# Start addresses of the weight copies modulo 128 bytes in a one-layer decoder trunk

## The chip, the core and the metric

One core of one Trainium2 chip. The metric is device time in microseconds (us) of one execution; it is measured in several runs, whose median is given.

## The reference

One decoder layer on 256 tokens with 2048 features, float32. The parts that matter here are the four matrix products whose weights stream from HBM; attention and convolution between them are shortened.

```python
h = rms_norm(x, norm1_g[l]) * (1.0 + sc1) + sh1
(fq, fk, fv, ff, nq, kc, vc, ksl, vsl, kwn, vwn, ng, ca, cg) = split_in(h @ w_in[l])
...
mixed = jnp.concatenate([o_fox, o_nsa, o_conv], axis=-1)
x = x + g1 * (mixed @ w_out[l])
h = rms_norm(x, norm2_g[l]) * (1.0 + sc2) + sh2
x = x + g2 * (jnp.square(jax.nn.relu(h @ w_mlp1[l])) @ w_mlp2[l])
```

`w_in` is 2048 x 5296, `w_out` 2048 x 2048, `w_mlp1` 2048 x 8192, `w_mlp2` 8192 x 2048. The modulation vectors `sh1` to `g2` come from a product of one vector with a 2048 x 12288 matrix.

## The kernel before, in words

**Precision by two parts.** Each float32 operand of a large product is split into hi (a copy rounded to float32r) and lo (the rest). A product is then three matmuls: hi with hi, hi with lo, lo with hi. ScalarE makes the hi copy of a weight block (`weight_hi`, L893), VectorE the lo copy (`weight_lo`, L1850), TensorE multiplies. The same holds for activations: `act_hi`/`act_lo` (normalized input, interleaved in the tile `act`), `u_hi`/`u_lo` (the squared relu), `fox_*`, `nsa_*`, `conv_*` (mixer outputs).

**Streaming.** Weights come in blocks of 1 MB into four `raw` buffers over SP's queue; each block is two halves of 128 x 1024 values. A half is copied into slot `j % 4` of `w_hi` and `w_lo` (four slots of 4096 bytes a partition each). TensorE's program is a fixed sequence of halves; semaphores `raw_full`, `hi_done`, `lo_done` and `pe_half` pass a half from DMA to ScalarE, VectorE, TensorE and back. The last group has eight slots, of which four are `w_hi`/`w_lo` and four are `end_hi`/`end_lo`, which lie in the region `hold`.

**Which operand is which.** A matmul has a stationary tile (128 x 128, read by a load of its own) and a moving operand (128 rows, up to 512 columns).

- *Feature products* (`feature_rows`, L1275 to L1277): weights stationary, `act` moving, 256 columns. Used for most of the input projection and for the first quarter of the up projection (four groups of eight halves, 24 matmuls a half).
- *Token products* (`token_rows`, L1299 to L1301): activations stationary, weights moving, 512 columns (176 in the tail). Used for the rest of the input projection, the output projection and the down projection, 12 matmuls a half.
- *Merged products* (`merged_rows`, L1285 and L1287): weights stationary; hi meets `act_hi` and `act_lo` side by side (512 columns), lo meets `act_hi` (256). Used for the other three quarters of the up projection, eight pairs a half.
- *Split halves* (`split_half`, L1345 to L1347): in 30 halves of the down projection a scheme with seven products instead of eight, each of three matmuls with 256 columns. Stationary are parts of `u` and the sums `s_hi`/`s_lo`, moving are parts of `w_hi`/`w_lo` and the sums `t_hi`/`t_lo`.

**Where the tensors lie.** Tensors of SBUF are allocated one behind the other; the first 16 KB of a partition are a scratch for DMA descriptors of the POOL queue. From the allocation order follow the start addresses modulo 128 bytes. All offsets inside these tiles that the large products use are multiples of 128 (except in the 176-column tail).

| tensors | used as | start modulo 128 |
|---|---|---|
| `raw`, `w_hi`, `w_lo` | weights | 0 |
| `mod_raw` (`t_hi`, `t_lo` later lie in it), `acc` (`s_hi`, `s_lo` of two sums) | modulation, split sums | 0 |
| `early3` (`s_hi`, `s_lo` of the first sum) | split sums | 32 |
| `arena` (`u_hi`, `u_lo`, `fox_*`, `conv_hi`, `late_raw`, ...) | activations | 32 |
| `hold` (`act`, `nsa_*`, `conv_lo`, `end_hi`, `end_lo`) | activations, last weights | 32 |

**Other work.** VectorE also multiplies the modulation matrix (L1857, L1868, loads `first_raw`, `mod_raw`, `late_raw`), makes softmax and evacuations. The POOL queue issues a few DMAs that add (`conv_b<-conv_q`: eight, each waiting for the one before).

Of the kernel before, what the change touches and what calls it, by code (L numbers as in the profile page):

```python
# [7 lines left out]
P = 128  # L8
# [68 lines left out]
ARENA = 68 * 1024 + 512  # L77
AT_XN = 47 * 1024 - 512

VECTOR_TAPS = [18, 22, 26]  # L80
# [159 lines left out]
def build(nc, x_d, c_d, wmod_d, bcol_d, bmod_d, n1_d, n2_d, fg_d, main_d, tail_d, bf_d, wck_d, wcv_d, pos_d,  # L240
# [7 lines left out]
    with ctx:  # L248
# [57 lines left out]


        arena = sb("arena", [P, ARENA // 4])
        hold = sb("hold", [P, 2 * KT * S])
# [533 lines left out]
        def _(act):  # L843
# [42 lines left out]

            def weight_hi(g, j, width=GW, end=False):

                act.wait_ge(raw_full[j // 2], (g + 1) * 16)
                dst = end_hi[j - 4] if end else w_hi[j % 4]  # L890
                if not end and not (isinstance(g, int) and g == 0 and j < 4):
                    act.wait_ge(pe_half, g * 8 + j - 3)
                A(dst[:, 0:2 * width], block_half(raw, j, width), ACT.Copy).then_inc(hi_done, 1)  # L893

            def split_hi(q, i, j):

                g = q * 8 + (G_MLP + i)
                act.wait_ge(raw_full[j // 2], (g + 1) * 16)
                act.wait_ge(pe_half, g * 8 + j - 3)
                A(w_hi[j % 4][:, HW:4 * HW], block_half(raw, j, GW)[:, HW:4 * HW], ACT.Copy).then_inc(hi_done, 1)  # L900

# [11 lines left out]
            def weight_hi_in(n):  # L913
                weight_hi(n // 8, n % 8, TAIL if n < IN_HALVES and UNITS[HALF_AT[n][0]][0] == TL else GW)

# [225 lines left out]
            last_squares(0)  # L1141
            weight_hi(G_MLP, 0)
            weight_hi(G_MLP, 1)
            first_rows(0)
            weight_hi(G_MLP, 2)
            last_squares(1)
            weight_hi(G_MLP, 3)
            first_rows(1)
# [41 lines left out]
            for n in range(4, 8 * HALVES):  # L1190
# [15 lines left out]
                if n // 8 - 4 in FIRST_SPLIT and n % 8 in SPLIT_HALVES:  # L1206
                    split_hi(0, n // 8, n % 8)
                    combined_hi(0, n // 8, n % 8)
                else:
                    weight_hi(G_MLP + n // 8, n % 8)  # L1210
# [54 lines left out]
        def _(pe):  # L1265
            mm = nc.tensor.matmul

            def feature_rows(par, j, k, kk, begin, end):

                for m in range(4):  # L1270
                    out = pair[par][:, m * S:(m + 1) * S]
                    cols = slice(kk * GW + m * P, kk * GW + (m + 1) * P)
                    hi, lo = w_hi[j % 4][:, cols], w_lo[j % 4][:, cols]

# [54 lines left out]
            def split_half(q, cg, j):  # L1329
# [43 lines left out]
            def last_down_group():  # L1373

                g = N_GROUPS - 1
                for tt in range(TT):
                    for n, j in enumerate(END_ORDER):
                        if tt == 0:
                            pe.wait_ge(u_ready, (QUARTERS - 1) * 4 + (j // 2 + 1))
                            pe.wait_ge(lo_done, g * 8 + (n + 1))  # L1380
                        weights = (w_hi[j], w_lo[j]) if j < 4 else (end_hi[j - 4], end_lo[j - 4])
                        for kk in range(2):
# [363 lines left out]
            def first_half():  # L1746
# [3 lines left out]
                for k in range(2):  # L1750
                    for m in range(4):
                        out = pair[UP_PAIR[0]][:, m * S:(m + 1) * S]
                        cols = slice(k * GW + m * P, k * GW + (m + 1) * P)
                        mm(out, w_hi[0][:, cols], act_hi[:, k, :], start=k == 0 and m % 2 == 0, stop=False,
                           skip_group_check=True)
                        mm(out, w_lo[0][:, cols], act_hi[:, k, :], start=False, stop=False, skip_group_check=True)
                pe.wait_ge(h2_ready, 1)
                for k in range(2):
                    for m in range(4):
                        out = pair[UP_PAIR[0]][:, m * S:(m + 1) * S]  # L1760
                        cols = slice(k * GW + m * P, k * GW + (m + 1) * P)
                        last = mm(out, w_hi[0][:, cols], act_lo[:, k, :], start=False, stop=False,
                                  skip_group_check=True)
                last.then_inc(pe_half, 1)

            def unread_products():

                pe.wait_ge(hi_done, G_MLP * 8 + 1)
                for n in range(6):
                    mm(pair[1][:, 0:GW], w_hi[0][:, 0:P], w_hi[0][:, 0:GW], start=True, stop=True)  # L1770

# [63 lines left out]
        def _(dve):  # L1835
# [9 lines left out]

            def weight_lo(g, j, width=GW, last=None):
                dve.wait_ge(hi_done, g * 8 + ((j if last is None else last) + 1))
                end = last is not None and j >= 4
                hi, lo = (end_hi[j - 4], end_lo[j - 4]) if end else (w_hi[j % 4], w_lo[j % 4])
                TTn(lo[:, 0:2 * width], block_half(raw, j, width), hi[:, 0:2 * width].bitcast(f32), ALU.subtract)\  # L1850
# [57 lines left out]
            def weight_lo_in(n):  # L1908
                weight_lo(n // 8, n % 8, TAIL if n < IN_HALVES and UNITS[HALF_AT[n][0]][0] == TL else GW)

# [372 lines left out]
            first_norm(0)  # L2283
            weight_lo(G_MLP, 0)
            weight_lo(G_MLP, 1)
            first_lo(0)
            last_residual(1)
            first_norm(1)
            weight_lo(G_MLP, 2)
            weight_lo(G_MLP, 3)  # L2290
            first_lo(1)
# [96 lines left out]
            def split_lo(q, i, j):  # L2388
# [3 lines left out]
                dve.wait_ge(hi_done, g * 8 + (j + 1))  # L2392
                TTn(w_lo[j % 4][:, HW:4 * HW], block_half(raw, j, GW)[:, HW:4 * HW],
                    w_hi[j % 4][:, HW:4 * HW].bitcast(f32), ALU.subtract).then_inc(lo_done, 1)
                dve.wait_ge(t_cast, split_count(q, i - 4, j))
# [49 lines left out]
            def mlp_quarter(q, final=False):  # L2445
                gating = gate_y()
                sharing = shared_sums()
                for i in range(8):
                    for j in range(HALVES):
# [32 lines left out]
                        else:  # L2482
                            weight_lo(q * 8 + (G_MLP + i), j)
                        if (i, j) in GATE_AT[:GATE_ROWS[q]]:
# [10 lines left out]
            for n in range(4, 8 * HALVES):  # L2495
# [24 lines left out]
                else:  # L2520
                    weight_lo(G_MLP + i, j)
                if n in LATE_MODS:
# [143 lines left out]
```

## Time and profile before

| | |
|---|---|
| runs | 1174.59 us median of 3 (1173.49 to 1175.37) |
| span of the profiled execution, first to last instruction | 1172.2 us |
| the median over this span | +2.4 us |
| instructions | 17842 |

The only time of the profiled execution is its span, 1172.2 us; the runs' median lies 2.4 us above it. Views are read as follows: windows give for each stretch how long an engine had at least one piece of work, with the number of pieces in brackets; the timeline gives start and duration of single pieces. Matmuls are pipelined, so the time that a matmul costs is the distance from its start to the start of the next, not its duration.

### The profile page before, as it was taken

What the parts mean: (1) busy time and instruction counts of PE and PEld (TensorE: products, weight loads), DVE (VectorE), ACT (ScalarE), POOL (GpSimd) and SP (SyncE); (2) the same over time, 40 slices, a digit from 0 to 9 for tenths busy, and PEclk for the clock granted to TensorE, in tenths of its full rate; (3) what the DMA queues carried; (4) which work ended last, traced back from release to release, by engine and by line L of the source; (5) the groups of instructions that cost most, each with busy time, mean ns of one, the idle gap of its engine ahead of it and who ended that gap; (6) DMA issues with size and microseconds to landing.
All of it is one profiled execution on the core that took longest, in us unless ns stands there. A gap on an engine that the chain in (4) does not pass through costs nothing.

```text
span 1172.2 us, 17842 instructions
## 1 busy us (share of the span) xinstructions
PE 1134.7 (97%) x7087; PEld 1005.2 (86%) x7087; DVE 983.7 (84%) x1182; ACT 641.5 (55%) x936; POOL 23.6 (2%) x40
## 2 busy tenths in 40 slices
PE   4999999999999999999999999999999999999996
PEld 4899989999887778999788888888888888888885
DVE  5998989988997988997887788987778987878774
ACT  6655458877775546544454445554455544445452
POOL 1000000100000000010000000000000000000000
PEclk6999999999999999999999999999999999999999
DMA  9999998878966897985657675657674667666451
GB/s 372 420 420 420 421 409 310 255 205 281 358 227 249 301 304 292 401 351 183 210 186 266 240 282 180 215 187 277 238 270 176 218 202 263 251 231 262 152 180 72
DMA packets 48322, 314.65 MB, mean 268 GB/s; under 512 B 6572, under 2 KB 8440, under 8 KB 11768
## 3 DMA queue, kind: packets, MB, share of 16 engines
q1 hardware_dynamic: 44592, 305.72, 70.1%
q0 software_dynamic: 1760, 5.26, 2.4%
q10 hardware_dynamic: 1896, 2.64, 0.8%
q8 instruction: 51, 0.84, 0.3%
q14 instruction: 23, 0.19, 0.0%
HBM read 305.20 MB, written 4.21 MB: 264 GB/s over the span
## 4 chain that ended last, share of the span: by engine, by line
PE 76%; DVE 11%; DMA 5%; ACT 4%; issue 3%; SPq 0%; ACTq 0%; DVEq 0%
PE quad L1285 15%; PE quad L1299 10%; PE quad L1300 10%; PE quad L1301 10%; PE quad L1287 8%; PE quad L1275 5%; PE quad L1276 5%; PE quad L1277 5%; DMA first_raw<-in_w_mod 3%; DVE w_lo L1850 3%; PE quad L1346 2%; PE quad L1345 2%; PE quad L1347 2%; DVE mod_raw L1857 2%; DMA mod_raw<-in_w_mod 2%
## 5 line engine op out<-in xcount | busy, mean ns | idle before, releaser
L893 ACT ACTIVATE w_hi<-raw 128x1024 fp32r<-128x1024 f32 (+1 forms) x342 | 355.4, 1044 | 304.9 <-PE quad L1301 115.9
L1850 DVE TENSOR_TENSOR w_lo<-raw,w_hi 128x1024 fp32r<-128x1024 f32 (+1 forms) x342 | 408.3, 1204 | 112.4 <-ACT w_hi L893 110.4
L1285 PE MATMUL quad<-act,w_hi 128*128 128x512 f32 x768 | 266.4, 390 | 0.0
L1275 PE MATMUL quad<-act,w_hi 128*128 128x256 f32 x760 | 215.2, 283 | 6.0 <-DVE w_lo L1850 3.9
L1287 PE MATMUL quad<-act,w_lo 128*128 128x256 f32 x768 | 216.6, 282 | 0.0
L1276 PE MATMUL quad<-act,w_hi 128*128 128x256 f32 x760 | 213.1, 280 | 0.0
L1277 PE MATMUL quad<-act,w_lo 128*128 128x256 f32 x760 | 213.1, 280 | 0.0
L1285 PEld LDWEIGHTS quad<-act,w_hi 128*128 128x128 f32 x768 | 144.2, 188 | 30.2
L1275 PEld LDWEIGHTS quad<-act,w_hi 128*128 128x128 f32 x760 | 144.1, 190 | 8.7 <-issue 4.6
L1299 PE MATMUL quad<-w_hi,u_hi 128*128 128x512 f32 x376 | 148.8, 396 | 0.6 <-DVE u_lo L2307 0.6
L1301 PE MATMUL quad<-w_hi,u_lo 128*128 128x512 f32 x376 | 148.7, 396 | 0.0
L1300 PE MATMUL quad<-w_lo,u_hi 128*128 128x512 f32 x376 | 148.7, 396 | 0.0
L1287 PEld LDWEIGHTS quad<-act,w_lo 128*128 128x128 f32 x768 | 145.1, 189 | 0.1
L1276 PEld LDWEIGHTS quad<-act,w_hi 128*128 128x128 f32 x760 | 144.1, 190 | 0.2
L1277 PEld LDWEIGHTS quad<-act,w_lo 128*128 128x128 f32 x760 | 144.0, 189 | 0.0
L1857 DVE CUSTOM_DVE_ANT_0 mod_raw<-mod_raw,acc 128x2048 f32<-128x2048 f32 x36 | 82.1, 2285 | 11.0 <-ACT acc L869 8.0
L1301 PEld LDWEIGHTS quad<-w_hi,u_lo 128*128 128x128 f32 x376 | 70.6, 188 | 17.0
L1299 PEld LDWEIGHTS quad<-w_hi,u_hi 128*128 128x128 f32 x376 | 70.6, 188 | 16.8 <-DVE u_lo L2307 1.2
L1300 PEld LDWEIGHTS quad<-w_lo,u_hi 128*128 128x128 f32 x376 | 70.6, 188 | 15.4
L1868 DVE SCALAR_TENSOR_TENSOR acc<-mod_raw,c_act,acc 128x2048 f32<-128x2048 f32 x31 | 72.7, 2346 | 0.2 <-DMA acc<-in_b_mod 0.2
L983 ACT ACTIVATE score<-score,neg_max 128x128 f32<-128x128 f32 x72 | 31.9, 444 | 40.8 <-DVE neg_max L1989 40.8
L900 ACT ACTIVATE w_hi<-raw 128x768 fp32r<-128x768 f32 x30 | 25.4, 847 | 47.2 <-PE quad L1347 24.2
(371 smaller groups left out, 1715.6 us busy)
## 6 DMA issues: line engine op xcount, KB each, us to landing
raw<-in_w_main SPq DMA_DIRECT2D x184, 1024.0 KB, 5.0
mod_raw<-in_w_mod SPq DMA_DIRECT2D x67, 1024.0 KB, 7.2
first_raw<-in_w_mod SPq DMA_DIRECT2D x14, 1024.0 KB, 15.3
late_raw<-in_w_mod SPq DMA_DIRECT2D x10, 1024.0 KB, 7.9
acc<-in_w_mod SPq DMA_DIRECT2D x4, 1024.0 KB, 12.5
conv_b<-conv_q POOLq DMA_DIRECT2D x8, 512.0 KB, 5.2
x_a<-in_x SPq DMA_DIRECT2D x2, 1024.0 KB, 7.2
x_scratch<-x SPq DMA_DIRECT2D x1, 2048.0 KB, 11.7
```

What stands on the lines that cost most here:

```text
L893: A(dst[:, 0:2 * width], block_half(raw, j, width), ACT.Copy).then_inc(hi_done, 1)
L1275: mm(out, hi, act_hi[:, k, :], start=begin and m % 2 == 0, stop=False, skip_group_check=True)
L1276: mm(out, hi, act_lo[:, k, :], start=False, stop=False, skip_group_check=True)
L1277: last = mm(out, lo, act_hi[:, k, :], start=False, stop=end, skip_group_check=True)
L1285: mm(out, w_hi[j % 4][:, cols], act_both[:, k, :, :].rearrange("p h t -> p (h t)"), start=begin, stop=False, skip_group_check=True)
L1287: last = mm(out[:, 0:S], w_lo[j % 4][:, cols], act_hi[:, k, :], start=False, stop=end, skip_group_check=True)
L1299: mm(out, t_hi, hi, start=begin, stop=False, skip_group_check=True)
L1300: mm(out, t_hi, lo, start=False, stop=False, skip_group_check=True)
L1301: last = mm(out, t_lo, hi, start=False, stop=end, skip_group_check=True)
L1850: TTn(lo[:, 0:2 * width], block_half(raw, j, width), hi[:, 0:2 * width].bitcast(f32), ALU.subtract)\
L1857: v.tensor_tensor_reduce(out=src[:, :], in0=src[:, :], in1=acc[0][:, :], scale=1.0, scalar=0.0, op0=ALU.mult, op1=ALU.add, accum_out=m_col ...
L1868: STT(out, src[:, :], c_act[:, bass.ds(k, 1)], out, ALU.mult, ALU.add).then_inc(mod_step, 1)
```

## The change: slots with 64 spare bytes and two homes

Every slot of `w_hi` and `w_lo` gets 64 bytes (16 values) more, and padding sets the first slot to residue 32. Since a slot is now 64 bytes over a multiple of 128, two views of each slot exist: NEAR starts at residue 32, FAR at residue 96. Which view a half is written to and read from depends on its product: token products take NEAR for hi and lo, feature products FAR for both, merged products FAR for hi and NEAR for lo, split halves FAR. `mod_raw` (and with it `t_*`) moves to residue 96, `acc` (with `s_*`) to 32; `arena` and `hold` stay at 32, `raw` at 0. The room comes from the descriptor scratch, which shrinks from 16 KB to 8 KB. The order of matmuls stays as it is.

```diff
+BEAT = 128
+READ_AT = 32
+SHIFT = 16
+NEAR, FAR = 0, 1
+BY_TOKEN, BY_FEATURE, MERGED = (NEAR, NEAR), (FAR, FAR), (FAR, NEAR)
+
+
+def kind_in(n):
+    return BY_TOKEN if n >= IN_HALVES or UNITS[HALF_AT[n][0]][0] in STRAIGHT else BY_FEATURE
...
-        w_hi = [sb(f"w_hi{i}", [P, 2 * GW], f32r) for i in range(4)]
-        w_lo = [sb(f"w_lo{i}", [P, 2 * GW], f32r) for i in range(4)]
+        def home(remainder):
+            gap = (remainder - nc.sbuf_base) % BEAT
+            if gap:
+                sb(f"gap_at_{nc.sbuf_base}", [P, gap // 4])
+
+        home(READ_AT)
+        w_hi_slot = [sb(f"w_hi{i}", [P, 2 * GW + SHIFT], f32r) for i in range(4)]
+        w_lo_slot = [sb(f"w_lo{i}", [P, 2 * GW + SHIFT], f32r) for i in range(4)]
+
+        def views(slots, far):
+            return [slots[i][:, (i + far) % 2 * SHIFT:(i + far) % 2 * SHIFT + 2 * GW] for i in range(4)]
+
+        w_hi, w_lo = ([views(slots, far) for far in range(2)] for slots in (w_hi_slot, w_lo_slot))
+        home(READ_AT + 4 * SHIFT)
         mod_raw = [sb(f"mod_raw{i}", [P, D]) for i in range(2)]
+        mod_at = nc.sbuf_base - 8 * D
+        home(READ_AT)
         acc = [sb(f"acc{i}", [P, D]) for i in range(2)]
-        acc_at, mod_at = nc.sbuf_base - 4 * D, nc.sbuf_base - 16 * D
+        acc_at = nc.sbuf_base - 4 * D
...
+        home(READ_AT)
         arena = sb("arena", [P, ARENA // 4])
...
-            def weight_hi(g, j, width=GW, end=False):
+            def weight_hi(g, j, width=GW, end=False, kind=BY_TOKEN):
...
-                dst = end_hi[j - 4] if end else w_hi[j % 4]
+                dst = end_hi[j - 4] if end else w_hi[kind[0]][j % 4]
...
-                            weight_hi(g, j)
+                            weight_hi(g, j, kind=MERGED if i < 4 else BY_TOKEN)
...
-                    hi, lo = w_hi[j % 4][:, cols], w_lo[j % 4][:, cols]
+                    hi, lo = w_hi[FAR][j % 4][:, cols], w_lo[FAR][j % 4][:, cols]
...
-                    mm(out, w_hi[j % 4][:, cols], act_both[:, k, :, :].rearrange("p h t -> p (h t)"),
+                    mm(out, w_hi[MERGED[0]][j % 4][:, cols], act_both[:, k, :, :].rearrange("p h t -> p (h t)"),
...
-                    last = mm(out[:, 0:S], w_lo[j % 4][:, cols], act_hi[:, k, :], start=False, stop=end,
+                    last = mm(out[:, 0:S], w_lo[MERGED[1]][j % 4][:, cols], act_hi[:, k, :], start=False, stop=end,
...
-                    hi, lo = weights if weights else (w_hi[j % 4], w_lo[j % 4])
+                    hi, lo = weights if weights else (w_hi[NEAR][j % 4], w_lo[NEAR][j % 4])
...
-                b11, b21, b22 = ((w_hi[j % 4][:, m * HW:(m + 1) * HW], w_lo[j % 4][:, m * HW:(m + 1) * HW])
+                b11, b21, b22 = ((w_hi[FAR][j % 4][:, m * HW:(m + 1) * HW], w_lo[FAR][j % 4][:, m * HW:(m + 1) * HW])
...
-    nc = _bacc.Bacc("TRN2", target_bir_lowering=False, num_devices=1)
+    nc = _bacc.Bacc("TRN2", target_bir_lowering=False, num_devices=1, dynamic_dma_scratch_size=8192)
```

The remaining lines hand the same choice to `weight_lo` and to the other callers of `weight_hi`.

## Rows read from the trace of the kernel before

**Rows 1.** Windows by stage: stretch in us, its length, then each engine's busy time (pieces)

```profile
core 0: us, PE busy (x) PEld busy (x) DVE busy (x) ACT busy (x) POOL busy (x), PEclk, DMA share, GB/s
0.00:112.00 112.00, 93.63 (x690) 89.19 (x690) 92.33 (x105) 68.10 (x96) 3.89 (x20) 0.91 0.99 407
112.00:172.00 60.00, 59.04 (x397) 54.16 (x398) 56.74 (x53) 27.46 (x32) 2.46 (x2) 1.00 1.02 417
...
419.00:456.00 37.00, 34.38 (x164) 27.76 (x165) 30.70 (x45) 22.72 (x42) 1.44 (x2) 1.00 0.96 333
456.00:500.00 44.00, 44.00 (x381) 44.00 (x380) 43.83 (x47) 24.91 (x33) 0.00 (x0) 1.00 0.90 355
...
558.00:1163.00 605.00, 604.41 (x3297) 522.62 (x3295) 485.37 (x499) 289.61 (x306) 0.00 (x0) 1.00 0.61 219
```

**Rows 2.** The chain that ended last: start in us, length in us, work

```profile
77.29 16.42 DMA first_raw<-in_w_mod
...
111.67 1.15 DVE w_lo L1850
...
462.55 0.44 PE quad L1742 x4
```

**Rows 3.** Timeline, token products: a matmul (PE) and a stationary tile's load (PEld)

```profile
1102.18 0.40 PE L1301 MATMUL quad<-w_hi,u_lo 128*128 128x512 f32 x1
1102.19 0.19 PEld L1299 LDWEIGHTS quad<-w_hi,u_hi 128*128 128x128 f32 x1
```

**Rows 4.** Timeline, token products: two starts with 120 matmuls (ten halves) between

```profile
1104.29 0.40 PE L1301 MATMUL quad<-w_hi,u_lo 128*128 128x512 f32 x1
...
1132.29 0.40 PE L1301 MATMUL quad<-w_hi,u_lo 128*128 128x512 f32 x1
```

**Rows 5.** Timeline, last group: first of four halves from end slots, then from w slots

```profile
1140.92 0.40 PE L1299 MATMUL quad<-end_hi,u_hi 128*128 128x512 f32 x1
...
1146.36 0.40 PE L1299 MATMUL quad<-w_hi,u_hi 128*128 128x512 f32 x1
...
1151.97 0.39 PE L1299 MATMUL quad<-end_hi,u_hi 128*128 128x512 f32 x1
```

**Rows 6.** Timeline, feature products: two starts with 240 matmuls (ten halves) between

```profile
505.01 0.28 PE L1277 MATMUL quad<-act,w_lo 128*128 128x256 f32 x1
...
533.01 0.28 PE L1277 MATMUL quad<-act,w_lo 128*128 128x256 f32 x1
```

**Rows 7.** Timeline, merged products: two starts with 96 pairs (twelve halves) between

```profile
660.31 0.39 PE L1285 MATMUL quad<-act,w_hi 128*128 128x512 f32 x1
...
693.59 0.39 PE L1285 MATMUL quad<-act,w_hi 128*128 128x512 f32 x1
```

**Rows 8.** Timeline, a split half: its first matmul, two inside, the next half

```profile
905.37 0.28 PE L1345 MATMUL quad<-w_hi,u_hi 128*128 128x256 f32 x1
...
907.04 0.28 PE L1347 MATMUL quad<-t_hi,s_lo 128*128 128x256 f32 x1
...
907.28 0.28 PE L1346 MATMUL quad<-t_lo,s_hi 128*128 128x256 f32 x1
...
907.87 0.39 PE L1299 MATMUL quad<-w_hi,u_hi 128*128 128x512 f32 x1
```

**Rows 9.** The costliest groups: count, busy us, mean ns of one, idle before

```profile
L1285 PE MATMUL quad<-act,w_hi 128*128 128x512 f32 x768 | 266.4, 390 | 0.0
...
L1299 PE MATMUL quad<-w_hi,u_hi 128*128 128x512 f32 x376 | 148.8, 396 | 0.6 <-DVE u_lo L2307 0.6
```

**Rows 10.** VectorE's groups by shape, same columns

```profile
L1850 DVE TENSOR_TENSOR w_lo<-raw,w_hi 128x1024 fp32r<-128x1024 f32 x334 | 404.1, 1221 | 111.8 <-ACT w_hi L893 109.9
...
L1850 DVE TENSOR_TENSOR end_lo<-raw,end_hi 128x1024 fp32r<-128x1024 f32 x4 | 4.7, 1222 | 3.5 <-ACT end_hi L893 3.5
```

**Rows 11.** DMA issues: count, KB each, median us from issue to landing

```profile
mod_raw<-in_w_mod SPq DMA_DIRECT2D x67, 1024.0 KB, 7.2
...
late_raw<-in_w_mod SPq DMA_DIRECT2D x10, 1024.0 KB, 7.9
conv_b<-conv_q POOLq DMA_DIRECT2D x8, 512.0 KB, 5.2
```

More of the change, by code:

```diff
@@ L899, in split_hi @@
                 act.wait_ge(pe_half, g * 8 + j - 3)
-                A(w_hi[j % 4][:, HW:4 * HW], block_half(raw, j, GW)[:, HW:4 * HW], ACT.Copy).then_inc(hi_done, 1)
+                A(w_hi[FAR][j % 4][:, HW:4 * HW], block_half(raw, j, GW)[:, HW:4 * HW], ACT.Copy).then_inc(hi_done, 1)
             def combined_hi(q, i, j):
@@ L913, in weight_hi_in @@
             def weight_hi_in(n):
-                weight_hi(n // 8, n % 8, TAIL if n < IN_HALVES and UNITS[HALF_AT[n][0]][0] == TL else GW)
+                weight_hi(n // 8, n % 8, TAIL if n < IN_HALVES and UNITS[HALF_AT[n][0]][0] == TL else GW,
+                          kind=kind_in(n))
             def scale_shift(b):
@@ L1141, in _ @@
             last_squares(0)
-            weight_hi(G_MLP, 0)
-            weight_hi(G_MLP, 1)
+            weight_hi(G_MLP, 0, kind=BY_FEATURE)
+            weight_hi(G_MLP, 1, kind=BY_FEATURE)
             first_rows(0)
-            weight_hi(G_MLP, 2)
+            weight_hi(G_MLP, 2, kind=BY_FEATURE)
             last_squares(1)
-            weight_hi(G_MLP, 3)
+            weight_hi(G_MLP, 3, kind=BY_FEATURE)
             first_rows(1)
@@ L1380, in last_down_group @@
                             pe.wait_ge(lo_done, g * 8 + (n + 1))
-                        weights = (w_hi[j], w_lo[j]) if j < 4 else (end_hi[j - 4], end_lo[j - 4])
+                        weights = (w_hi[NEAR][j], w_lo[NEAR][j]) if j < 4 else (end_hi[j - 4], end_lo[j - 4])
                         for kk in range(2):
@@ L1753, in first_half @@
                         cols = slice(k * GW + m * P, k * GW + (m + 1) * P)
-                        mm(out, w_hi[0][:, cols], act_hi[:, k, :], start=k == 0 and m % 2 == 0, stop=False,
+                        mm(out, w_hi[FAR][0][:, cols], act_hi[:, k, :], start=k == 0 and m % 2 == 0, stop=False,
                            skip_group_check=True)
-                        mm(out, w_lo[0][:, cols], act_hi[:, k, :], start=False, stop=False, skip_group_check=True)
+                        mm(out, w_lo[FAR][0][:, cols], act_hi[:, k, :], start=False, stop=False, skip_group_check=True)
                 pe.wait_ge(h2_ready, 1)
@@ L1761, in first_half @@
                         cols = slice(k * GW + m * P, k * GW + (m + 1) * P)
-                        last = mm(out, w_hi[0][:, cols], act_lo[:, k, :], start=False, stop=False,
+                        last = mm(out, w_hi[FAR][0][:, cols], act_lo[:, k, :], start=False, stop=False,
                                   skip_group_check=True)
@@ L1769, in unread_products @@
                 for n in range(6):
-                    mm(pair[1][:, 0:GW], w_hi[0][:, 0:P], w_hi[0][:, 0:GW], start=True, stop=True)
+                    mm(pair[1][:, 0:GW], w_hi[FAR][0][:, 0:P], w_hi[FAR][0][:, 0:GW], start=True, stop=True)
             def first_up():
@@ L1844, in link, with weight_lo @@
                 dve.wait_ge(dve_c, chain[0])
-            def weight_lo(g, j, width=GW, last=None):
+            def weight_lo(g, j, width=GW, last=None, kind=BY_TOKEN):
                 dve.wait_ge(hi_done, g * 8 + ((j if last is None else last) + 1))
                 end = last is not None and j >= 4
-                hi, lo = (end_hi[j - 4], end_lo[j - 4]) if end else (w_hi[j % 4], w_lo[j % 4])
+                if end:
+                    hi, lo = end_hi[j - 4], end_lo[j - 4]
+                else:
+                    hi, lo = w_hi[kind[0]][j % 4], w_lo[kind[1]][j % 4]
                 TTn(lo[:, 0:2 * width], block_half(raw, j, width), hi[:, 0:2 * width].bitcast(f32), ALU.subtract)\
@@ L1908, in weight_lo_in @@
             def weight_lo_in(n):
-                weight_lo(n // 8, n % 8, TAIL if n < IN_HALVES and UNITS[HALF_AT[n][0]][0] == TL else GW)
+                weight_lo(n // 8, n % 8, TAIL if n < IN_HALVES and UNITS[HALF_AT[n][0]][0] == TL else GW,
+                          kind=kind_in(n))
             def first_modulation(m):
@@ L2283, in _ @@
             first_norm(0)
-            weight_lo(G_MLP, 0)
-            weight_lo(G_MLP, 1)
+            weight_lo(G_MLP, 0, kind=BY_FEATURE)
+            weight_lo(G_MLP, 1, kind=BY_FEATURE)
             first_lo(0)
@@ L2288, in _ @@
             first_norm(1)
-            weight_lo(G_MLP, 2)
-            weight_lo(G_MLP, 3)
+            weight_lo(G_MLP, 2, kind=BY_FEATURE)
+            weight_lo(G_MLP, 3, kind=BY_FEATURE)
             first_lo(1)
@@ L2392, in split_lo @@
                 dve.wait_ge(hi_done, g * 8 + (j + 1))
-                TTn(w_lo[j % 4][:, HW:4 * HW], block_half(raw, j, GW)[:, HW:4 * HW],
-                    w_hi[j % 4][:, HW:4 * HW].bitcast(f32), ALU.subtract).then_inc(lo_done, 1)
+                TTn(w_lo[FAR][j % 4][:, HW:4 * HW], block_half(raw, j, GW)[:, HW:4 * HW],
+                    w_hi[FAR][j % 4][:, HW:4 * HW].bitcast(f32), ALU.subtract).then_inc(lo_done, 1)
                 dve.wait_ge(t_cast, split_count(q, i - 4, j))
@@ L2520, in _ @@
                 else:
-                    weight_lo(G_MLP + i, j)
+                    weight_lo(G_MLP + i, j, kind=BY_FEATURE if i < 4 else BY_TOKEN)
                 if n in LATE_MODS:
```

4 lines of the change are left out of this document (2 added, 2 removed).

## The prediction

> **What bounds the kernel now.** I read the windows by stage first. From 558 to 1163 us TensorE is busy in 604.41 of 605 us at a granted clock of 1.00 (2.4 GHz), VectorE in 485.37 of them, and the DMA engines' share is 0.61 [rows 1]. So this half of the span is as long as its matmuls are far apart. Before 112 us the DMA share is 0.99, and the chain of waits there runs over DMA and VectorE (a first_raw load of 16.42 us at 77 us, then w_lo until 112.8) [rows 1, 2]: a faster matmul gains nothing there. From 456 to 500 us TensorE is full, but VectorE is busy in 43.83 of 44 us as well [rows 1].
>
> Then I read single instructions in the timeline, because busy time doesn't show a matmul's price (pieces overlap). The load of the next stationary tile begins 0.01 us after the matmul before it [rows 3], so each matmul reads its moving operand while the next one's stationary tile is being read. I call "distance" the difference of these two start addresses within 128 bytes. Start-to-start times:
>
> - Token products (512 columns, u stationary at residue 32, w moving at 0; distance 32): 120 matmuls in 28.00 us, **233.3 ns** [rows 4]. 512 columns at 2.4 GHz are 213.3, so 20.0 are overhead.
> - In the last group the same u tiles meet end_hi and end_lo (residue 32, distance 0): 24 matmuls from 1140.92 to 1146.36 us, **226.7 ns**; the next 24, again with w at residue 0, until 1151.97, 233.8 ns [rows 5]. Same products, same stationary tiles, one engine state: the 7 ns go with the place of the moving copy.
> - Feature products (256 columns, distance 32 the other way): 240 in 28.00 us, **116.7 ns**, 10.0 over the 106.7 of their columns [rows 6].
> - Merged pairs (512, then 256, both distance 32): 96 pairs in 33.28 us, **346.7 ns** a pair [rows 7].
> - Split halves: 21 matmuls of 256 columns in 2.50 us, 119.0 ns. Inside, where s and t both lie at residue 0 (distance 0), two take 0.24 us, **120 ns** each [rows 8].
>
> So at 512 columns distance 0 is the best seen, at 256 columns distance 0 is the worst seen and 32 better. Distance 64 stands nowhere in this trace.
>
> **The change, part by part.** After it, token and output products are at distance 0; feature and split products at 64; in a merged pair the 512-column matmul (next load: w_lo, NEAR) at 0 and the 256-column one (next load: w_hi, FAR) at 64. No instruction, wait, DMA or order of work is added or removed.
>
> Price of 256 columns at distance 64, bounded by the nearest rows: above by 120 ns, the distance 0 of rows 8 (what 64 would be if the pattern repeated every 64 bytes); worse still by the largest overhead seen, 20.0 ns at 512 columns, which makes 126.7. Below by 110 ns: four transposes, each with its own stationary tile, take 0.44 us [rows 2], so tiles can follow each other at that rate. I take **113.3 ns**: one more step of 3.3 ns, since from distance 0 to 32 the time fell from 120 to 116.7.
>
> 1. Token products of the MLP: 3 lines x 376 [rows 9] = 1128, each 233.3 - 226.7 = 6.6 ns less: 7.4 us. All lie after 456 us on TensorE's own chain.
> 2. Merged pairs: 768 [rows 9]; 346.7 becomes 226.7 + 113.3 = 340.0: 6.7 ns x 768 = 5.1 us.
> 3. Split products: 30 halves x 21 = 630, 119.0 to 113.3: 3.6 us.
> 4. First up groups: 32 halves x 24 = 768, 116.7 to 113.3: 2.6 us. The cover is thin here: VectorE is full until 500 us [rows 1]. Of the 2.6, some 1.2 (14 halves of 24 x 3.4 ns) are at risk.
> 5. Before 456 us only the stretches where the chain is on TensorE count: 397 matmuls from 112 to 172 us at a mixed 4 ns (1.6 us) and up to 164 from 419 to 456 at 6.6 (1.1 us) [rows 1]. In between softmax and evacuations hand over, and after 172 VectorE takes the chain; I take 2.0 of the 2.7.
> 6. The copies themselves: VectorE's subtraction takes 1221 ns into w_lo at residue 0 and 1222 into end_lo at 32 [rows 10]: nothing.
> 7. Loads of mod_raw go to residue 96: late_raw, at residue 32, lands in 7.9 us, mod_raw in 7.2 [rows 11]. They run at different times, so 0.7 us is an upper bound for one load; I take 0, since nearly all have spare time. Three or so lie on the early chain: up to 2 us worse. That the place makes loads faster, nothing hints at.
> 8. The 8 KB of scratch serves the POOL queue. Its largest user, conv_b's eight additions (5.2 us to landing) [rows 11], waits in the code for each before the next, so no queue of descriptors builds up; no cost. The tail after 1163 us is untouched.
>
> Sum: 7.4 + 5.1 + 3.6 + 2.6 + 2.0 = 20.7 us. The profiled span of 1172.2 becomes 1151.5; the runs' median of 1174.6 is 2.4 over that span, so **1154 us**. VectorE's 485 us of work in the long stage then stand against some 588, so it doesn't become the bound.
>
> One rule speaks against all this. In rows 5 the same product costs 7 ns more or less by the place of its moving operand, with the next load always running beside it. The Trainium skill (TensorE: Matmul & The Clock Gate, "Step-by-step: what each phase is for") states that the moving operand and LDWEIGHTS have independent read ports, so that loading the next tile takes no read bandwidth from the running matmul; by that alone, place would not matter and the sum would be 0. Rows 5 contradict it.
>
> **The rivals.**
>
> *A: at 256 columns distance 64 is no better than now.* For it: nothing in the trace shows 64. Then 7.4 of the tokens remain, at most 1.3 from the 512-column half of the pairs (1.7 ns x 768) and 1.1 of the early ones: 9.8 us, 1165 us. If it is the 120 ns of distance 0, pairs gain nothing, split and feature products lose 0.6 and 2.5: about 1169.
>
> *B: distance 64 is the bad place for 256 columns* (the slower case). The mechanism: the two reads collide as often as a 512-column product at distance 32 shows, 20.0 ns. 126.7 ns a matmul costs 10.0 x 768 in the first up groups (7.7), 6.7 x 768 in the pairs (5.1), 7.7 x 630 in the splits (4.9), and some 2 before 456 us; less the tokens' 7.4 it is +12: 1187 us. It turns slower from 122 ns on (2166 matmuls of 256 columns against 7.4 us). Against it: at 256 columns 120 ns is the most the rows show as a steady state.
>
> *C: it reaches the floor of 110 ns.* Features 5.1, pairs 7.7, splits 5.7, tokens 7.4, early 2.5 of some 3.7: 28.4 us, 1146 us. Against it: it needs two steps at once.
>
> *D: place is not the cause.* end_hi differs from w_hi also in lying above u instead of below it. If that, or nothing in the layout, makes the 7 ns, moving the copies by 32 or 96 bytes leaves 1174.6. Against it: the 120 ns of rows 8 appear where residues are equal although the region is that of the other splits. The rule of the Trainium skill quoted above (TensorE: Matmul & The Clock Gate) would give the same time as D.
>
> **How the numbers follow.** Forecast 0.45, A 0.25, C 0.13, D 0.10, B 0.07. 0.2% (2.3 us) is about what a measurement of this kernel can tell from no change. Forecast, A and C are faster (0.83), D is the same (0.10), B slower (0.07). The range leaves out D, B and the bad end of A: from C's end, 1145, to 1167, which holds A at 1165.
>
> **What would show it.** In the timeline: 226 to 227 ns between token products (mean duration of L1299 down from 396 to near 390 ns, as L1285 has now [rows 9]); a merged pair at 340 ns; feature products at 113. If tokens stay at 233, it is D; if features are at 117 or 120, A; above 122, B. VectorE's and ScalarE's mean times and the DMA landings must stay. I am wrong on step 4 if TensorE shows waits for w_lo between 456 and 500 us, and on steps 4 and 5 if the start of the long stage (558 us in rows 1) moves by much more or less than 4.6 us.

## The result, and the profile after

The changed kernel takes **1164.22 us** (median of 4 runs, 1163.12 to 1166.99), against 1174.04 for the kernel before on the same chip: a ratio of 0.992, 95% interval 0.9908 to 0.9932, or 9.8 us less. Forecast were 1154 us, 20.6 us less: the time lies inside the stated range, but under half of the gain came. The execution profiled below took 1166.99 us with a span of 1165.0, the slowest of the four, and stands 7.2 us of span under the one of before.

First the windows by stage, for the kernel after; the long stage is cut at 1155 us, since the tail begins 8 us earlier. They answer to [rows 1].

```profile
core 0: us, PE busy (x) PEld busy (x) DVE busy (x) ACT busy (x) POOL busy (x), PEclk, DMA share, GB/s
...
112.00:172.00 60.00, 60.00 (x407) 55.30 (x406) 56.93 (x53) 28.61 (x34) 2.47 (x2) 1.00 1.02 416
...
456.00:500.00 44.00, 44.00 (x390) 44.00 (x390) 43.83 (x48) 26.24 (x35) 0.00 (x0) 1.00 0.89 343
500.00:558.00 58.00, 57.85 (x449) 55.03 (x448) 48.74 (x50) 29.47 (x34) 5.90 (x3) 1.00 0.73 268
558.00:1155.00 597.00, 596.36 (x3291) 517.75 (x3290) 485.12 (x499) 289.44 (x305) 0.00 (x0) 1.00 0.62 222
```

The long stage still hangs on TensorE (busy in 596.36 of 597 us, clock 1.00), and VectorE still has its 485 us of work there. No new wait took the gain. So the matmuls themselves must be farther apart than forecast. The timeline of the kernel after shows how. Here are the starts of five consecutive token halves, 12 matmuls each, from the copy slots 0, 1, 2, 3 and 0 again (before, ten halves took 28.00 us [rows 4]):

```profile
1100.75 0.39 PE L1328 MATMUL quad<-w_hi,u_hi 128*128 128x512 f32 x1
...
1103.47 0.40 PE L1328 MATMUL quad<-w_hi,u_hi 128*128 128x512 f32 x1
...
1106.26 0.40 PE L1328 MATMUL quad<-w_hi,u_hi 128*128 128x512 f32 x1
...
1109.06 0.39 PE L1328 MATMUL quad<-w_hi,u_hi 128*128 128x512 f32 x1
...
1111.79 0.39 PE L1328 MATMUL quad<-w_hi,u_hi 128*128 128x512 f32 x1
```

The halves take 2.72, 2.79, 2.80 and 2.73 us: 226.7 ns a matmul from slot 0, 232.5 and 233.3 from slots 1 and 2, 227.5 from slot 3. **Half the slots have the forecast's price, half have nearly the old one.** The merged products show the same beat. Each of these halves has 8 pairs, slots 0, 1, 2, 3 and 0 again (answers to [rows 7]):

```profile
643.23 0.39 PE L1314 MATMUL quad<-act,w_hi 128*128 128x512 f32 x1
...
645.95 0.40 PE L1314 MATMUL quad<-act,w_hi 128*128 128x512 f32 x1
...
648.75 0.39 PE L1314 MATMUL quad<-act,w_hi 128*128 128x512 f32 x1
...
651.53 0.39 PE L1314 MATMUL quad<-act,w_hi 128*128 128x512 f32 x1
...
654.26 0.39 PE L1314 MATMUL quad<-act,w_hi 128*128 128x512 f32 x1
```

That is 340.0, 350.0, 347.5 and 341.3 ns a pair, each read to about 1 ns; over all 24 halves of a slot the means are 340.2, 350.2, 346.7 and 341.5. Slots 0 and 3 come to the forecast's 340 or near it; slots 1 and 2 are no better than the 346.7 of before, or worse.

The allocation in the diff says why. From here on, distance is the start of the next stationary tile less the start of the running moving tile, modulo 256. A slot is 4096 + 64 = 4160 bytes long, so each slot begins 64 bytes further on, modulo 256, than the one before it; 64 more are added in every second slot. Modulo 128 all four NEAR views lie at residue 32, as u does. **Modulo 256 they lie at 160, 32, 32 and 160**, and u at 160. So the distance is 0 in slots 0 and 3, and 128 in slots 1 and 2. I had worked out the distance within 128 bytes, where the two are the same. The FAR views lie at 224, 224, 96 and 96; against `act` at 160 that is distance 64 in slots 0 and 1, and 192 in slots 2 and 3.

Feature products: two starts with 240 matmuls (ten halves) between, 27.48 us, 114.5 ns each against 116.7 [rows 6]:

```profile
505.01 0.28 PE L1304 MATMUL quad<-act,w_hi 128*128 128x256 f32 x1
...
527.45 0.28 PE L1304 MATMUL quad<-act,w_hi 128*128 128x256 f32 x1
...
532.49 0.28 PE L1304 MATMUL quad<-act,w_hi 128*128 128x256 f32 x1
```

The mean hides two prices. The first 198 of them, up to 527.45 us, take 22.44 us or 113.3 ns each, the forecast's price, in slots at distance 64 and at 192 alike. At 527.8 us, where a half begins, two starts come 145 and 191 ns after the ones before; the rest of this half and the next half run at 117.8 ns, and from 533.5 us on, where slot 0 brings the distance back from 192 to 64, it is 113.3 again.

A split half, its first and its last (21st) matmul: 2.36 us for twenty, 118.0 ns (answers to [rows 8]). The halves of a group differ (118.0, 116.7, 114.7), because in the second some and in the third most of the products run at 113 to 114 ns and the others at 116 to 122:

```profile
895.82 0.28 PE L1374 MATMUL quad<-w_hi,u_hi 128*128 128x256 f32 x1
...
898.18 0.28 PE L1376 MATMUL quad<-t_hi,u_lo 128*128 128x256 f32 x1
```

Groups of the kernel after, TensorE's and VectorE's, as in [rows 9, 10]. The token line's mean fell from 396 to 393 ns where 390 was forecast: a mean over two prices. The copies' mean stays within 1 ns (1221 before).

```profile
L1328 PE MATMUL quad<-w_hi,u_hi 128*128 128x512 f32 x376 | 147.7, 393 | 0.8 <-DVE u_lo L2340 0.6
...
L1882 DVE TENSOR_TENSOR w_lo<-raw,w_hi 128x1024 fp32r<-128x1024 f32 x334 | 404.1, 1222 | 104.9 <-ACT w_hi L921 104.3
```

DMA issues after, to compare with [rows 11]: all three kinds land 0.3 to 0.4 us later, mod_raw, whose place within 256 bytes changed, hardly more than the two whose place didn't.

```profile
mod_raw<-in_w_mod SPq DMA_DIRECT2D x67, 1024.0 KB, 7.6
late_raw<-in_w_mod SPq DMA_DIRECT2D x10, 1024.0 KB, 8.2
conv_b<-conv_q POOLq DMA_DIRECT2D x8, 512.0 KB, 5.5
```

Start-to-start times over all matmuls of a kind after 456 us, without those that follow a wait, close the account of the long part:

| kind | count | before, ns | after, ns | gain, us | forecast, us |
|---|---|---|---|---|---|
| token (512 columns) | 1173 | 233.1 | 229.8 | 3.9 | 7.4 |
| merged pair | 768 | 346.7 | 344.6 | 1.6 | 5.1 |
| split (256 columns) | 630 | 118.4 | 116.4 | 1.2 | 3.6 |
| feature (256 columns) | 744 | 117.2 | 114.3 | 2.1 | 2.6 |

These make 8.8 us. The part before lost 1.2: the first product of late_raw, the same instruction in both, starts at 465.8 us before and 467.1 after. The 8.8 less 1.2 is 7.6; the spans differ by 7.2, the rest being the few matmuls behind waits and the tail.

### The profile page after: what moved, and what is told of

Its sections match the earlier page's. It is cut to its first block, busy times and chain, and to the rows that moved or that the text cites. A ratio compares the mean times of both kernels' runs of the same rounds, so it can differ in the third digit from the quotient of the medians.

```text
span 1165.0 us, 17842 instructions
## 1 busy us (share of the span) xinstructions
PE 1126.8 (97%) x7087; PEld 1000.1 (86%) x7087; DVE 983.4 (84%) x1182; ACT 642.1 (55%) x936; POOL 23.6 (2%) x40
## 4 chain that ended last, share of the span: by engine, by line
PE 75%; DVE 12%; DMA 5%; ACT 5%; issue 4%; SPq 0%; ACTq 0%; DVEq 0%
PE quad L1314 15%; PE quad L1328 10%; PE quad L1330 9%; PE quad L1329 9%; PE quad L1316 8%; PE quad L1304 5%; PE quad L1305 4%; PE quad L1306 4%; DVE w_lo L1882 3%; DMA first_raw<-in_w_mod 3%; PE quad L1374 2%; PE quad L1376 2%; PE quad L1375 2%; DMA mod_raw<-in_w_mod 2%; DVE mod_raw L1889 2%
```

## The experiments

In the texts on record the theories are numbered as they stood when each was written.

**First question: is the repeat 256 bytes, and does the distance alone make the price?** The theory after the comparison: yes to both, so the change would have brought the forecast's terms 1 and 2 had all slots been at distance 0. The rivals: a repeat of 128 bytes, with something else slowing slots 1 and 2, or the place itself as no cause. Four runs tell them apart: a kernel that measures the price by itself, and three that differ from the change only in where tensors lie, with slots a multiple of 256 bytes long so that all four behave alike.

*map* leaves the whole layer out; it ran once, as did map2 and map3 below. 60 matmuls in a row for each distance of 0 to 480 bytes, each with a stationary tile of its own:

```
for r in dist:              # r = 0, 32, ... 480
    for n in range(60):
        matmul(bank[n % 2][:, 0:512], d[r][:, n % 4 * P:(n % 4 + 1) * P], mov[:, 0:512])
...                         # the same with 256 columns, then pairs (512 at 0, 256 at r)
```

> This kernel leaves out the whole layer: it copies x to out and times matmuls on one moving tile with the stationary tile at 16 distances (0 to 480 bytes in steps of 32, distance = stationary minus moving start address), 60 matmuls each, first with 512 columns, then with 256, then pairs of 512 (distance 0) and 256 (distance 0 to 224). Nothing else runs beside them. Theory 1 (the pattern repeats every 256 bytes): 512 columns take 227 ns at 0 and 256 and 231 to 234 ns at 128 and 384; 256 columns take 119 to 120 ns at 0 and 256 and 113 to 115 near 64. Theory 2 (the pattern repeats every 128 bytes as the change assumes, and the rest of the lost gain comes from ScalarE and VectorE writing the slots meanwhile): 512 columns take 227 ns at 0, 128, 256 and 384 alike; 256 columns 113 ns at 64, 192, 320 and 448 alike.

Measured, start to start (ns), within a series:

| distance, bytes | 0 | 32 | 64 | 96 | 128 | 160 | 192 | 224 | 256 | 288 |
|---|---|---|---|---|---|---|---|---|---|---|
| 512 columns | 226.7 | 233.3 | 233.3 | 234.3 | 232.4 | 233.3 | 228.8 | 233.3 | 226.7 | 233.3 |
| 256 columns | 120.0 | 118.3 | 117.8 | 117.4 | 118.7 | 120.0 | 117.8 | 117.8 | 120.0 | 118.3 |

The rest up to 480 repeats the eight values. The windows of this run show it without arithmetic, since equal stretches hold more or fewer matmuls: 12 us each of 512 columns at distances 0, 32, 128, 224 and 256.

```profile
core 0: us, PE busy (x), PEclk, DMA share, GB/s
29.00:41.00 12.00, 12.00 (x55) 1.00 0.01 1
43.00:55.00 12.00, 12.00 (x53) 1.00 0.00 0
85.00:97.00 12.00, 12.00 (x53) 1.00 0.01 1
127.00:139.00 12.00, 12.00 (x53) 1.00 0.00 0
141.00:153.00 12.00, 12.00 (x55) 1.00 0.00 0
```

55 at 0 and again at 256, 53 at 128: the repeat is 256 bytes, with next to no DMA (a share of 0.01 at most) and matmuls alone at work. For 512 columns that settles the failed step. At 256 columns the map doesn't show the 113.3 ns that the kernels reach, nor do its pairs show 340 (the best are 346.7); that remained open.

*even64*: the change with slots of 4352 bytes, NEAR at distance 0 and FAR at 64 in every slot (192 for the split products, where FAR is the moving tile).

```diff
-BEAT = 128
+BEAT = 256
...
-        w_hi_slot = [sb(f"w_hi{i}", [P, 2 * GW + SHIFT], f32r) for i in range(4)]
+        w_hi_slot = [sb(f"w_hi{i}", [P, 2 * GW + 64], f32r) for i in range(4)]
...
-            return [slots[i][:, (i + far) % 2 * SHIFT:(i + far) % 2 * SHIFT + 2 * GW] for i in range(4)]
+            start = (0, 16)[far]
+            return [slots[i][:, start:start + 2 * GW] for i in range(4)]
...
-        home(READ_AT + 4 * SHIFT)
+        home(READ_AT + 64)
```

`w_lo_slot` is changed in the same way. With BEAT at 256, u and `act` lie at 32 modulo 256 as well.

> The changed kernel with slots 4096 + 256 bytes long, so that all eight slots have the same residue modulo 256: tokens at distance 0 in every slot, feature products and the 256-column half of a merged pair at 64, split products at 192. Theory 1: token products fall from 229.8 to about 227 ns (1128 in the MLP, some 3.2 us), merged pairs to about 342, time 1160 to 1161 us. Theory 2: nothing changes, 1164 us, tokens stay at 229 to 231 ns.

Measured: **1158.33 us** (1157.46 to 1159.07), ratio 0.9868 (0.9851 to 0.9884), 15.5 us under the kernel before and faster than both kernels, and below theory 1's 1160 to 1161. Its timeline has, as pairs of starts, 120 token products in 27.22 us, 96 merged pairs in 32.64, and 240 feature products in 27.20:

```profile
1104.56 0.40 PE L1330 MATMUL quad<-w_lo,u_hi 128*128 128x512 f32 x1
...
1131.78 0.39 PE L1330 MATMUL quad<-w_lo,u_hi 128*128 128x512 f32 x1
```

```profile
660.22 0.39 PE L1315 MATMUL quad<-act,w_hi 128*128 128x512 f32 x1
...
692.86 0.39 PE L1315 MATMUL quad<-act,w_hi 128*128 128x512 f32 x1
```

```profile
505.12 0.28 PE L1305 MATMUL quad<-act,w_hi 128*128 128x256 f32 x1
...
532.32 0.28 PE L1305 MATMUL quad<-act,w_hi 128*128 128x256 f32 x1
```

226.8, 340.0 and 113.3 ns: the prices of the forecast (token products over the whole time after 456 us: 228.0). Only the split products (117.9) stay where they were. The first product of late_raw starts at 463.8 us, 2.0 earlier than before.

*token128*: as even64, with NEAR at distance 128 in every slot, which modulo 128 is the place of the change.

```diff
...
+            start = (32, 16)[far]
...
```

> As even64, but the home of token products lies 128 bytes further: distance 128 modulo 256 in every slot (and the 512-column half of a merged pair at 128). Modulo 128 this is the same place as in the change. Theory 1: tokens take 231 to 234 ns in all slots, merged pairs get longer by some 4 ns, time 1168 to 1172 us. Theory 2: same as the changed kernel, 1164 us.

Measured: 1175.39 us (1174.42 to 1178.03), ratio 1.0014 (1.0004 to 1.0024), above theory 1's 1168 to 1172 and far from theory 2's 1164. Tokens 232.2 ns, merged pairs 353.3, features 113.5 to 114. With all slots at 128 the whole gain is gone: the pairs lose 6.6 x 768 = 5.1 us against before, and features (2.5) and tokens (1.1) give back less than that. Theory 1 had the tokens right and the pairs' loss too small.

*one_home*: as even64, with everything at distance 0.

```diff
...
+            start = (0, 0)[far]
...
-        home(READ_AT + 4 * SHIFT)
+        home(READ_AT + 0)
```

> Slots as in even64, but one home for all products, at the residue of the activations: every large product is at distance 0. It separates the token part from the 256-column part. Theory 1: tokens 227 ns (7 us less than before in the MLP), features and splits 119 to 120 ns (2.5 us more than before), merged pairs 347 ns as before: 1168 to 1171 us. Theory 2: tokens about 230, so 1171 to 1174 us.

Measured: 1176.34 us (1174.86 to 1178.38), ratio 1.0024 (1.0014 to 1.0033), above both theories' ranges. Tokens 227.6, features 120.4, merged pairs 353.3, splits 119.6. Tokens gain 6.4 us, features and pairs lose 2.4 and 5.1, splits 0.8. Tokens, features and splits are as theory 1 had them; the pairs, expected at 347, are not. So two homes are needed, and the 120 ns of [rows 8] was rightly read as the price of distance 0.

**Second question: does the place of the moving tile count too, and why do the map's 256-column series not reach 113.3?** Beside it stand the change's scratch by itself, and a third home for the split products.

*map2* (the layer left out again): the moving tile at residues 0, 32, 64 and 96, and more kinds of pairs.

> This kernel leaves out the whole layer as map does. Here the moving tile itself lies at 0, 32, 64 or 96 modulo 256, against stationary tiles at 0 to 224 in steps of 32: 32 places with 512 columns, then with 256, then pairs on the moving tile at 32. The question is why 256 columns at distance 64 took 117.8 ns in map (moving at 0) but 113.5 ns in even64 (moving at 32). Theory 1a (only the distance counts; the kernel's 113.5 comes from alternating between several moving tiles): 117.8 ns at distance 64 in all four rows. Theory 1b (the place of the moving tile counts as well): 113.5 ns at moving 32, stationary 96, and other values elsewhere; a pair with distances 0 and 64 (moving 32, next tiles 32 and 96) takes 340 ns.

At 512 columns the four places of the moving tile gave the same row of prices, so the distance counts and the place does not. At 256 columns the rows agree as well, except at distance 224: 117.8 at the first and last place, 116.7 at the two between (and 116.7 at the first place in map3 below, so that is not the place either). By the allocations, all tiles of map, map2 and map3 lie 32 bytes further modulo 256 than the texts say, since the padding ahead of them is counted from an unaligned address; the distances hold. The moving tile of map thus lay at 32, where `act` lies in even64, and a different place can't be what parts the two. The pairs fell out of every simple reading: (512 at 0, 256 at 64) took 353.1 in one series and 349.9 in a later one, (0, 0) 353.2 and 346.8. **The same instructions at the same addresses have several steady states.** The distance alone can't give two times.

*split64*: even64 with a third home that puts the split products at distance 64 as well.

```diff
-NEAR, FAR = 0, 1
+NEAR, FAR, SPLIT = 0, 1, 2
...
+            start = (0, 16, 48)[far]
...
-        home(READ_AT + 4 * SHIFT)
+        home(READ_AT + 192)
...
-                b11, b21, b22 = ((w_hi[FAR][j % 4][:, m * HW:(m + 1) * HW], w_lo[FAR][j % 4][:, m * HW:(m + 1) * HW])
+                b11, b21, b22 = ((w_hi[SPLIT][j % 4][:, m * HW:(m + 1) * HW], w_lo[SPLIT][j % 4][:, m * HW:(m + 1) * HW])
...
```

> even64 with a third home for split halves: w, t_hi and t_lo at residue 224 instead of 96, so that split products are at distance 64 instead of 192 (stationary at 32). Theory 1a: they fall from 117.9 to 113.5 ns like the feature products, 630 times 4.4 ns = 2.8 us, time 1155.5 us. Theory 1b: it depends on whether moving 224 acts as moving 32 or as moving 0 did in map; if the latter, nothing is gained and the time stays at 1158 us.

Measured: 1157.8 us (1157.11 to 1160.81), ratio 0.9864 (0.9848 to 0.9881), which is even64's within the intervals. The split products stay at 117.8 ns, the map's value at 64; in the same kernel the feature products, at 64 too, take 113.3 in all 25 settled halves. So step 3 of the forecast is not rescued by the right distance.

*scratch8*: the kernel before with the 8 KB of scratch alone.

```diff
-    nc = _bacc.Bacc("TRN2", target_bir_lowering=False, num_devices=1)
+    nc = _bacc.Bacc("TRN2", target_bir_lowering=False, num_devices=1, dynamic_dma_scratch_size=8192)
```

> The kernel before with the 8 KB scratch alone; every tensor keeps its residue modulo 256. All theories: no change, 1174 us within 0.2%. If the smaller scratch held up the POOL queue, its waits and the time would grow.

Measured: 1174.13 us, ratio 1.0001 (0.9991 to 1.001). It costs nothing.

**Third question: does the way in decide the state, and does the home of mod_raw matter?**

*map3* (the layer left out): the same series of 256 columns and of pairs behind four lead-ins.

```
for lead in (turned, paused, tokens, equal):   # fp32 matmuls, a wait, 512 columns at 0, 256 columns at 0
    for r in (0, 64, 96, 192, 224):
        lead()
        for n in range(48): mm(dist[r], 256, 0)
...                                            # pairs (512 at, 256 at): (0, 64), (0, 0), (0, 192), (224, 224)
```

> The whole layer is left out; only timed matmuls run. Each series of 48 matmuls of 256 columns (or 24 pairs, or 24 matmuls of 512) is preceded by one of four lead-ins: eight matmuls in plain fp32, a pause in which TensorE waits for ScalarE, 24 matmuls of 512 columns at distance 0, or 24 of 256 columns at distance 0. Theory 1c (the distance within 256 bytes allows several steady states, and the way in decides which): after fp32 matmuls or a pause, 256 columns at distance 64 take 113.3 ns; after 512-column matmuls 117.8 ns; pairs (0, 64) take 340 ns after at least one lead-in and 350 to 353 after others. Rival 2 (the distance alone decides, and the kernel's 113.3 ns come from something else in its streams): 117.8 ns at distance 64 after all four lead-ins, and each pair has one time whatever comes before it. Both expect 226.7 ns for 512 columns at distance 0 after all four.

Measured, in ns, in the steady part at the end of each series (the waits lowered the granted clock ahead of some, to 0.79 over 74 to 82 us; after a wait 512 columns at 0 had just come back to 227 within their 24, after the other three they took about 226.7). A pair is named by the distance of its 512-column product, then of its 256-column one:

| lead-in | 256 at 64 | 256 at 192 | pair (0, 64) | pair (0, 0) | pair (0, 192) |
|---|---|---|---|---|---|
| fp32 matmuls | 117.8 | 117.8 | 350.0 | 346.7 | 340.0 |
| a wait | 117.8 | 117.8 | 350.0 | 353.3 | 340.0 |
| 512 columns at 0 | 117.8 | 117.8 | **340.0** | 353.3 | 340.0 |
| 256 columns at 0 | 117.8 | **113.3** | 350.0 | 353.3 | 340.0 |

Three windows of 5 us, 256 columns at 192 after fp32 matmuls, after 512 columns and after 256 columns at 0, show the state by their counts:

```profile
51.20:56.20 5.00, 5.00 (x45) 1.00 0.00 0
148.60:153.60 5.00, 5.00 (x45) 1.00 0.00 0
193.60:198.60 5.00, 5.00 (x47) 1.00 0.01 3
```

Rival 2 falls: one pair has 340 or 350 ns by what ran before it, and one 256-column series 113.3 or 117.8. The part of theory 1c that names the entries falls too: at distance 64 none of the four reaches 113.3 for 256 columns, though even64's feature products do. So what ran before decides among the states; which entry leads to which state is open. Each entry was tried once here, but chance is unlikely: in even64 all 96 merged halves take 340.0 ns a pair, except the first of each quarter, which takes 342 every time. The one that matters most here agrees with the kernels: pairs (0, 64) that follow 512-column products at 0, as merged products follow token products in even64, take 340.0 ns.

*even64_mod32*: even64 with mod_raw back at residue 32.

```diff
-        home(READ_AT + 64)
+        home(READ_AT)
```

> As even64, with the two mod_raw tiles (and t, which lies in them later) back at residue 32. Theory 1 (the matmuls' distance makes the change's gain, and the home of mod_raw costs or gives nothing): the same per-matmul times as even64 (tokens 227 to 228 ns, merged pairs 340, features 113.5), and the time within 2 us of even64's 1158.3; the first product of late_raw starts within 1 us of even64's 463.8 us. Rival 3 (the home of mod_raw shifts the part before 456 us): the same per-matmul times, but that start at 466 to 468 us, as in the change (467.1), and a time of 1160.5 to 1162.5.

Measured: 1160.3 us (1159.12 to 1161.48), ratio 0.9886 (0.987 to 0.9903), 2.0 over even64, at the edge of what theory 1 allows; the intervals of the two ratios overlap, the ranges of the runs just don't. late_raw's first product starts at 463.3 us, so the home of mod_raw doesn't delay the early part. What differs is the split products, whose t lies there (119.3 instead of 117.9 ns, 0.9 us over 630), and the feature products, whose price changes on the way (114.9 ns in the mean, 114.1 in even64). Windows of 13.5 us in this run, then in even64:

```profile
core 0: us, PE busy (x), PEclk, DMA share, GB/s
510.00:523.50 13.50, 13.50 (x121) 1.00 0.85 337
525.00:538.50 13.50, 13.50 (x117) 1.00 0.67 240
```

```profile
510.00:523.50 13.50, 13.50 (x122) 1.00 0.83 327
525.00:538.50 13.50, 13.50 (x122) 1.00 0.72 258
```

Up to 524.0 us they take 113.3 ns as in even64. Where the next half begins, one start comes 193 ns after the one before; from there to their end, six halves on, they take 117.8. A pause of some 80 ns moved the same instructions, at the same addresses and the same granted clock, from one steady state to the other, which costs some 0.6 us. That is the clearest answer to the second question: 113.3 and 117.8 are two states of one kind of product at distance 64, and neither the place nor the alternation of moving tiles (theory 1a) parts them. The pause comes 0.1 us behind the end of a w_lo copy (523.94 us), so a wait for that copy fits it; the views name none. Nor does a pause always lead to 117.8: the run of halves that begins at 469.6 us has 201 ns between its first two starts, and 113.3 followed.

**Where the early part went.** Compared instruction by instruction, the kernel after is 0.9 us ahead of the one before at 356 us and 0.6 behind at 371. Windows of the kernel after in between:

```profile
core 0: us, PE busy (x) PEld busy (x) DVE busy (x) ACT busy (x) POOL busy (x), PEclk, DMA share, GB/s
355.00:360.00 5.00, 3.37 (x15) 2.27 (x14) 4.97 (x12) 1.69 (x8) 0.00 (x0) 1.00 0.73 252
360.00:362.00 2.00, 1.76 (x8) 1.67 (x9) 0.83 (x1) 2.00 (x6) 0.00 (x0) 0.58 0.87 369
362.00:364.00 2.00, 2.00 (x7) 1.57 (x6) 2.00 (x2) 0.26 (x1) 0.00 (x0) 0.56 0.33 57
```

And of the kernel before:

```profile
355.00:360.00 5.00, 3.78 (x20) 2.55 (x20) 4.86 (x16) 0.76 (x3) 0.00 (x0) 1.00 0.74 233
360.00:362.00 2.00, 1.39 (x10) 1.16 (x11) 0.90 (x1) 2.00 (x8) 0.00 (x0) 1.00 0.82 336
362.00:364.00 2.00, 2.00 (x11) 1.60 (x10) 1.92 (x2) 1.17 (x4) 0.00 (x0) 1.00 0.33 139
```

The granted clock is 0.58 and 0.56 for most of 4 us, near the lower of TensorE's two levels (1.2 GHz), and 7 matmuls start where 11 did. Before that TensorE had idled, 1.53 us at a stretch, waiting for a softmax tile (score). VectorE then waits for it; its next score piece, first in the kernel after, then in the one before:

```profile
367.63 0.29 DVE L2022 CUSTOM_DVE_ANT_0 score<-quad,bias_t 128x128 f32<-128x128 f32 x1 [3.03 <-PE quad L1528]
```

```profile
366.99 0.29 DVE L1989 CUSTOM_DVE_ANT_0 score<-quad,bias_t 128x128 f32<-128x128 f32 x1 [1.48 <-PE quad L1499]
```

1.5 us more of waiting. The profiled executions of split64 and token128 show such a dip as well (0.50 to 0.66 in their windows from 362 to 366 us), those of even64, even64_mod32, one_home, scratch8 and the kernel before don't. What tips it isn't settled: the idle time ahead is 1.49 to 1.57 us in all eight. The medians may well hold runs without it. The profiled execution of the change is the slowest of its four, with a mean granted clock of 0.987 where the others have 0.990 and 0.991, and the medians' 9.8 us fit the table's 8.8 and the 0.9 gained by 356 us; but no trace of those runs shows it. Some 0.6 us more is lost between 371 and 465 us, which I did not trace.

## Why the prediction was wrong

- **The step that failed** is the definition in the second paragraph: "the difference of these two start addresses within 128 bytes". The copy slots of before are 4096 bytes long, so all four lie at one distance and its token rows hold no two places 128 bytes apart; the 128 is the diff's constant BEAT, which I took over without a row for it. It cost half of step 1 and two thirds of step 2: slots 1 and 2 are at distance 128 (232.4 ns in the map), so tokens gained 3.9 instead of 7.4 us and pairs 1.6 instead of 5.1. even64 shows both prices as worked out, once the distance is 0: 226.8 and 340.0 ns. That the pair's price is the sum of its two products' is in part luck: the maps hold pairs at the same distances that take 350.
- **Step 3** (splits, 3.6 us) was mis-sized for another reason: it carried the price of 113.3 over to all 256-column products. At distance 64 throughout the split products take 117.8 ns (split64), and the change's mix of places gave 1.2 us. One price per distance does not exist at 256 columns.
- **Step 4** (features) held: 113.3 ns in even64 and, up to 527 us, in the change too, at distance 192 as at 64. That 64 gives 113.3 is luck as well, since the same products can settle at 117.8 (even64_mod32). The mean of 114.3 and the 2.1 of 2.6 us come from the two halves behind the pause at 527.8 us and from the first halves, which run between other work (116.2 over the 135 up to 475 us); even64's mean is 114.1. From 456 to 500 us the thin cover did not give way: TensorE is full there.
- **Step 5** (2.0 us before 456) failed in the profiled execution, in part by a clock dip that costs 1.5 us. even64, whose profiled execution has no dip, is ahead by just the 2.0, but not where they were forecast: by 0.3 at 169 us and by 1.6 at 356. The 1.6 us for 112 to 172 us came in neither: in the change 407 matmuls ran there instead of 397, but six of these ten were left over from before 112 us (684 there instead of 690), and VectorE's work that ends the stretch (conv_y, at 169.4 us before) began only 0.35 us earlier (0.33 in even64). That part wasn't tried by itself.
- **Steps 6, 7 and 8** held: copies at 1222 ns, no delay from mod_raw's home (even64_mod32), nothing from the scratch (scratch8).
- **The rivals.** A's 1165 us was the right number by a wrong way: features do gain, while tokens don't reach 227 in half the slots. For the split products at 64 it nearly held (117.8 in split64, 118.4 before). B and C did not occur. D falls: one_home and token128 differ in the places alone, and their token products by 4.6 ns each.
- The rule weighed in the prediction, from the Trainium skill (TensorE: Matmul & The Clock Gate, "Step-by-step: what each phase is for"), that loading the next stationary tile takes no read bandwidth from the running matmul, disagrees with the map: 226.7 to 234.3 ns for the same product by the distance alone.
- Had the distance been taken within 256 bytes, with distance 128 left at the price of before and split products at 118, the same working would have come to some 9 us in the MLP, about 1165.5 us, which is within 1.5 us of the median.

## What to carry to other kernels

Where a price hangs on an address, find the length of its repeat before placing anything: work out each buffer's start modulo twice and four times the supposed repeat, above all when padding makes consecutive buffers drift. In the profile, split a mean by buffer, and by time: a line's 393 ns looked like a small gain and was two prices, 227 and 233, slot by slot; the features' 114.5 was 113.3 up to a pause and 117.8 behind it. A kernel that places two homes should check both against the products that read them, and take the price from a row of the same kind of stream.

## What the runs showed of the hardware that I had not expected

- Start-to-start time of f32r matmuls, each with a new stationary tile, depends on where that next tile starts relative to the running moving tile, modulo 256 bytes: at 512 columns 226.7 ns at 0, 228.8 at 192, 232.4 to 234.3 elsewhere. The absolute place doesn't matter there (map2). Why, no run shows.
- At 256 columns, and in pairs of 512 and 256, several steady states exist at the same addresses: 113.3 or 117.8 ns (distance 192 in map3, 64 in even64_mod32), 340 or 350 ns (pair). Each held until the series ended, the distance changed or a pause came; a pause of some 80 ns was enough to change it.
- The granted clock fell to between 0.50 and 0.66 in 2 us windows from 360 to 366 us in three of the profiled executions and stayed at 1.00 in the other five, with almost the same idle time ahead (1.49 to 1.57 us in all).
